# Two DMA queues instead of one for the weights of the adaLN modulation

## The chip, the cores and the metric

The kernel runs on one core of a Trainium2 chip. Its time is device time in microseconds (us) of one execution; the profile's times are counted from the start of the span, the first instruction of the program.

## The reference

Two layers of a hybrid decoder: a Mamba-2 branch and a chunked gated MLP, merged by learned gates, then a dense SwiGLU in the first layer and a mixture of eight experts in the second. 256 prompt tokens and 8 sample tokens go through at once. Every layer scales, shifts and gates with vectors that come from a conditioning input c (one row for the prompt, one for each sample, 9 in all). That product is what the change touches:

```python
for l in range(DEPTH):                                  # DEPTH = 2
    mod = jax.nn.silu(c) @ W['w_mod'][l] + W['b_mod'][l]        # w_mod[l]: 1024 x 6144, f32
    sh1, sc1, g1, sh2, sc2, g2 = [t[:, None, :] for t in jnp.split(mod, 6, axis=-1)]
    h = rmsnorm(x, W['mix_pre_g'][l]) * (1 + sc1) + sh1
    ...                                                 # the branches
    x = x + g1 * rmsnorm(merged @ W['w_o'][l], W['mix_post_g'][l])
    h = rmsnorm(x, W['ffn_pre_g'][l]) * (1 + sc2) + sh2
    ...                                                 # the feed-forward part
    x = x + g2 * rmsnorm(f, W['ffn_post_g'][l])
```

## The kernel before, in words

All weights stream through SBUF in chunks of 1024 rows by 256 columns of f32, 1 MB each, and each chunk is split in two parts of lower precision: ScalarE copies it to `whi` (rounded), VectorE subtracts that from it to give `wlo`. TensorE multiplies with both parts, so a product keeps f32 accuracy.

The modulation of both layers is the first stage of the program: 2 x 24 = 48 chunks of `w_mod`, numbered 0 to 47. What each engine does for chunk m:

- **SP (SyncE)** fetches it (line 460) into the buffer `raw6[m % 6]`. There are six: `raw01` twice, `raw2`, the tensor `hf` that is used later, and `raw45` twice. Before it overwrites one, it waits until VectorE has split the chunk that lay there, m-6 (`lo_ready`, line 459). The first six need no wait.
- **ScalarE** waits for the transfer (`raw_full[m % 6]`) and until TensorE has finished chunk m-3 (`w_used`), and writes `whi[m % 3]` (line 1104; for chunk 0 line 1108). After that it copies the product of chunk m-2 out of PSUM (`mod_rows`, line 1091).
- **VectorE** writes `wlo[m % 3]` (line 1476), and copies the finished columns of chunk m-4 to `mod` (line 1483).
- **TensorE** does 16 matrix products with 256 columns (lines 679 and 680) and then four small ones that fold the parts of chunk m-2 together (line 669).

Semaphores alone set the order between engines; on each engine the order is that of the code. The first 24 chunks are written out, two bodies of three chunks to a turn of the six buffers, with other work put between them: constants, transposes ("turns") of parameters, state and x after the chunks 9 to 11, 12 to 14 and 15 to 17, and the first norm of x around chunks 17 to 23. After those there is a loop (`Fori`), and the last six chunks are written out again. SP runs a loop over six chunks from chunk 6 on.

GpSimd's own DMA queue loads parameters, the prompt, the samples and small tables in the same first 30 us. After chunk 47 SP goes on with the columns of `w_in` (line 285) through two of the buffers.

Of the kernel before, what the change touches and what calls it, by code (L numbers as in the profile page):

```python
# [11 lines left out]
P = 128  # L12
MT = 2
CW = MT * P
# [21 lines left out]
def hybrid_ssd_chunkmlp_moe_step(nc, A, O):  # L36
# [12 lines left out]
    L = A["w_in"].shape[0]  # L49
    T = S + B  # L50
    KT = D // P
# [16 lines left out]
    R3 = 3  # L68
# [13 lines left out]
    n = q = 0  # L82
# [8 lines left out]
    R6 = 2 * R3  # L91
    M6 = n // R6
    for l in range(L):
        for name in ("xbc", "dt", "v", "u", "z", "ga", "gb"):
            k = IN_CHUNKS.get(name, 1)
# [28 lines left out]
    with ctx:  # L124
        def sb(name, shape, dt=F32, where=ctx):
# [107 lines left out]
        raw6 = raw + [b[:, 0:KT * CW].rearrange("p (k c) -> p k c", k=KT)  # L233
                      for b in (hf[:, :, :].rearrange("p k t -> p (k t)"), raw45[:, 0], raw45[:, 1])]
# [22 lines left out]
        sem = {s: ctx.enter_context(nc.semaphore(s)) for s in SEMAPHORES}  # L257
        raw_full = [sem[f"raw_full{s}"] for s in range(R6)]
# [16 lines left out]
        def loop(eng, count, body, peel=0):  # L275
            for i in range(peel):
                body(i)
            if count > peel:
                with eng.Fori(0, count - peel) as i:
                    body(i + peel)  # L280


        def load(sp, n, slot, dst_cols, src, nk=KT):
            sp.wait_ge(sem["lo_ready"], n - 1)
            sp.dma_start(raw[slot][:, 0:nk, 0:dst_cols], src).then_inc(raw_full[slot], 16)
# [5 lines left out]
        def load_phase(sp, key, w, col0, count):  # L291
            n0 = N0[key]
            wv = w.rearrange("(k p) m -> p k m", p=P)

            def body(i):
                for c in range(2):
                    a = sp.snap(col0 + CW * c + 2 * CW * i)
                    load(sp, n0 + c + 2 * i, (n0 + c) % 2, CW, wv[:, :, bass.ds(a, CW)])
            loop(sp, count // 2, body)
# [17 lines left out]
        def in_ring(j, half):  # L317

            return (SN * half + j) % R6, (SN * half + j) // R6
# [22 lines left out]
        def crowded(eng):  # L342

            eng.wait_ge(sem["flag_ready"], 1)
            return eng.value_load(flag[0:1, 0:1]) > 0
# [100 lines left out]
        @block.sync  # L446
        def _(sp):
            sp.wait_ge(sem["ctok_zero"], 1)
            sp.dma_start(ctok[0:1, :], A["c_prompt"]).then_inc(sem["c_in"], 16)
            sp.dma_start(ctok[1:1 + B, :], A["c_sample"]).then_inc(sem["c_in"], 16)  # L450
            per = 6 * KT // MT
            for l in range(L):
                wv = A["w_mod"][l].rearrange("(k p) m -> p k m", p=P)

                def body(i):
                    for c in range(R6):
                        a = sp.snap(R6 * CW * i + CW * c)
                        if not (isinstance(i, int) and l == 0):
                            sp.wait_ge(sem["lo_ready"], l * per + c - R6 + 1 + R6 * i)
                        sp.dma_start(raw6[c], wv[:, :, bass.ds(a, CW)]).then_inc(raw_full[c], 16)  # L460
                loop(sp, per // R6, body, 1 if l == 0 else 0)
            for l in range(L):
                load_phase(sp, ("xbc", l), A["w_in"][l], IN_COL["xbc"], IN_CHUNKS["xbc"])
                n = N0["dt", l]
                load(sp, n, n % 2, H, A["w_in"][l].rearrange("(k p) m -> p k m", p=P)[:, :, D + CD:D + CD + H])
                for name in ("v", "u", "z", "ga", "gb"):
                    load_phase(sp, (name, l), A["w_in"][l], IN_COL[name], IN_CHUNKS[name])
                for name, w in (("cmlp_out", A["w_cmlp_out"]), ("ssd_out", A["w_ssd_out"]), ("w_o", A["w_o"])):
                    load_phase(sp, (name, l), w[l], 0, KT // MT)

                def expert(e, wg, wu, wd):
                    n0 = N0["gu", l]
                    gv, uv = (w.rearrange("(k p) m -> p k m", p=P) for w in (wg, wu))
                    dv = wd.rearrange("(k p) m -> p k m", p=P)

                    def gates(i):
                        a = sp.snap(CW * i)
                        for c, w in enumerate((gv, uv)):
                            load(sp, n0 + c + 2 * i + EN * e, (n0 + c) % 2, CW, w[:, :, bass.ds(a, CW)])
                    with sp.Fori(0, FT // MT) as i:  # L480
                        gates(i)
                    n1 = N0["wd", l]

                    def downs(i):
                        for g in range(2):
                            a = sp.snap(2 * CW * i + g * CW)
                            for s, (k0, nk) in enumerate(KG):
                                c = g * len(KG) + s
                                load(sp, n1 + c + 2 * len(KG) * i + EN * e, (n1 + c) % 2, CW,
                                     dv[:, k0:k0 + nk, bass.ds(a, CW)], nk)  # L490
                    with sp.Fori(0, KT // MT // 2) as i:
                        downs(i)

                if l % 2 == 0:
                    expert(0, A["ffn_wg"][l // 2], A["ffn_wu"][l // 2], A["ffn_wd"][l // 2])
                    continue
                with sp.If(crowded(sp)):
                    with sp.Fori(0, E) as e:
                        expert(e, A["exp_wg"][l // 2, e], A["exp_wu"][l // 2, e], A["exp_wd"][l // 2, e])
                with sp.Else():  # L500
                    def fetch_expert(half, two, last):
                        e = sp.snap(2 * two + half)
                        gv, uv = (w[l // 2, e].rearrange("(k p) m -> p k m", p=P) for w in (A["exp_wg"], A["exp_wu"]))
                        dv = A["exp_wd"][l // 2, e].rearrange("(d k p) m -> d p k m", k=DK, p=P)

                        def fetch(j, b, src, shape=lambda raw: raw):
                            slot, turn = in_ring(j, half)
                            if turn == 0 and slot == R3:
                                sp.wait_ge(sem["h_turned"], 3)
                            sp.wait_ge(sem["lo_ready"], NX + j - R6 + 1 + SN * half + 2 * SN * two + R6 * b)  # L510
                            sp.dma_start(shape(raw6[slot]), src).then_inc(raw_full[slot], 16)

                        def pair(b, q):
                            a = sp.snap(CW * R3 * b + CW * q)
                            for c, w in enumerate((gv, uv)):
                                fetch(2 * q + c, b, w[:, :, bass.ds(a, CW)])
                        pairs(sp, pair)
                        for d in range(FD):
                            fetch(2 * FP + d, 0, dv[d], lambda raw: raw.rearrange("p k c -> p (k c)").rearrange(
                                "p (k m) -> p k m", k=DK))  # L520
                    by_twos(sp, fetch_expert)
# [536 lines left out]
        def _(act):  # L1058
# [27 lines left out]
            def mod_rows(m, c):  # L1086

                act.wait_ge(sem["w_used"], m + 1)
                if not isinstance(m, int) or m >= R3:
                    act.wait_ge(sem["folded"], m - 2)  # L1090
                act.activation(mtok[0:CL + NC, c, :], acc[0:CL + NC, c, 0:CW], ACT.Copy).then_inc(sem["mt_ready"], 1)

            NM = N0["xbc", 0]

            def mod_body(i, half, last=False):

                first = isinstance(i, int) and i == 0 and half == 0
                for c in range(R3):
                    m = R3 * half + c + 1
                    if not (last and c == R3 - 1):  # L1100
                        act.wait_ge(raw_full[m % R6], 16 * (m // R6 + 1) + 16 * i)
                        if not (first and c < 2):
                            act.wait_ge(sem["w_used"], m - R3 + 1 + R6 * i)
                        act.activation(whi[m % R3], raw6[m % R6], ACT.Copy).then_inc(sem["hi_ready"], 1)
                    if not (first and c == 0):
                        mod_rows(R6 * i + R3 * half + c - 1, (c - 1) % R3)
            act.wait_ge(raw_full[0], 16)
            act.activation(whi[0], raw[0], ACT.Copy).then_inc(sem["hi_ready"], 1)
            for b in range(MOD_PEEL):
# [15 lines left out]
            for l in range(L):  # L1125
# [78 lines left out]
                n = N0["cmlp_out", l]  # L1204
# [788 lines left out]
```

## Time and profile before

| | |
|---|---|
| time, median of 3 runs | 2124.11 us (2120.57 to 2131.53) |
| the profiled execution | 2128.61 us, its span 2126.9 us |
| TensorE (PE) busy in the span | 1906.1 us, 90% |
| VectorE (DVE) | 1455.9 us, 68% |
| ScalarE (ACT) | 1111.1 us, 52% |
| hardware DMA queue q1 | 441.65 MB, 63.4% of 16 engines |
| software DMA queue q0 (GpSimd's) | 21.94 MB, 3.3% |
| mean granted clock of TensorE | 0.919 of full speed |

The stage that the change touches is the first 8% of the span, and the shares above are those of the whole program. So the stage's own rows have to be read: when each chunk is issued, when it lands, when it is split. A row of ScalarE that ends with "<-DMA raw<-in_w_mod_dram" was ready and waited for the transfer: its start is the landing.

### The profile page before, as it was taken

To read this page: it belongs to the slowest core of one execution; us is meant where nothing else is said; L and a number is where in the kernel's file an instruction comes from. 1 tells how busy PE (TensorE), PEld (TensorE's weight loads), DVE (VectorE), ACT (ScalarE), POOL (GpSimd) and SP (SyncE) were. 2 spreads that over 40 slices of the span, in tenths; PEclk is the share of its full clock that TensorE was granted. 3 is DMA by queue.
4 is the path that set the end of the run, shared out by engine and by line. 5 is a ranking of instruction groups with operands and counts; after the bars stand their busy time and mean duration, and the time that the engine had idled before them with its cause. 6 is when DMAs were issued, how large, how long until landed. Compare 5 with 4: busy or idle time off the path is not lost.

```text
span 2126.9 us, 34205 instructions
## 1 busy us (share of the span) xinstructions
PE 1906.1 (90%) x13176; PEld 1764.4 (83%) x13176; DVE 1455.9 (68%) x1709; ACT 1111.1 (52%) x1070; POOL 63.4 (3%) x97
## 2 busy tenths in 40 slices
PE   6998999878699959998977799999999899999995
PEld 5888998778699959987866598979898898889894
DVE  5695678375545455685675488877887787868785
ACT  5674456143344334462432376756766576657672
POOL 4000002000000000011000000000000000000000
PEclk8999999688899989997887599999999999999997
DMA  9994647214255535554130599988999799979990
GB/s 310 318 321 155 195 134 241 77 60 132 90 182 170 173 94 157 173 188 149 60 109 20 179 337 321 343 284 266 359 306 322 233 358 306 341 235 356 299 357 38
DMA packets 379511, 465.02 MB, mean 219 GB/s; under 512 B 10419, under 2 KB 351619, under 8 KB 379394
## 3 DMA queue, kind: packets, MB, share of 16 engines
q1 hardware_dynamic: 372370, 441.65, 63.4%
q0 software_dynamic: 7040, 21.94, 3.3%
q8 instruction: 73, 1.20, 0.2%
q14 instruction: 28, 0.23, 0.0%
HBM read 452.84 MB, written 10.92 MB: 218 GB/s over the span
## 4 chain that ended last, share of the span: by engine, by line
PE 79%; DVE 10%; ACT 4%; DMA 3%; issue 2%; SPq 0%; DVEq 0%; POOL 0%; ACTq 0%; POOLq 0%
PE acc L367 9%; PE acc L368 8%; PE acc L369 8%; PE acc L991 8%; PE acc L992 8%; PE acc L993 8%; PE acc L1024 3%; PE acc L1026 3%; PE acc L1025 3%; PE ms L956 2%; PE acc L679 2%; PE ms L615 2%; PE acc L680 2%; DVE wlo L311 1%; PE acc L1038 1%
## 5 line engine op out<-in xcount | busy, mean ns | idle before, releaser
L331 DVE TENSOR_TENSOR wlo<-raw,whi 128x2048 fp32r<-128x2048 f32 x220 | 503.7, 2291 | 125.3 <-ACT whi L326 124.9
L367 PE MATMUL acc<-xhi,whi 128*128 128x264 f32 x1584 | 470.8, 297 | 64.8 <-DVE xlo L1409 46.7
L326 ACT ACTIVATE whi<-raw 128x2048 fp32r<-128x2048 f32 x220 | 420.9, 1913 | 109.3 <-PE acc L1026 74.7
L369 PE MATMUL acc<-xhi,wlo 128*128 128x264 f32 x1584 | 462.8, 292 | 0.0
L368 PE MATMUL acc<-xlo,whi 128*128 128x264 f32 x1584 | 462.5, 292 | 0.0
L991 PE MATMUL acc<-whi,hghi 128*128 128x256 f32 x1408 | 407.8, 290 | 8.2 <-DVE wlo L331 6.1
L311 DVE TENSOR_TENSOR wlo<-raw,whi 128x2048 fp32r<-128x2048 f32 x112 | 256.7, 2292 | 219.1 <-ACT whi L306 218.8
L993 PE MATMUL acc<-whi,hglo 128*128 128x256 f32 x1408 | 400.0, 284 | 0.0
L992 PE MATMUL acc<-wlo,hghi 128*128 128x256 f32 x1408 | 399.6, 284 | 0.0
L367 PEld LDWEIGHTS acc<-xhi,whi 128*128 128x128 f32 x1584 | 313.4, 198 | 76.7 <-issue 60.3
L368 PEld LDWEIGHTS acc<-xlo,whi 128*128 128x128 f32 x1584 | 313.4, 198 | 0.2
L369 PEld LDWEIGHTS acc<-xhi,wlo 128*128 128x128 f32 x1584 | 311.4, 197 | 0.0
L991 PEld LDWEIGHTS acc<-whi,hghi 128*128 128x128 f32 x1408 | 269.7, 192 | 10.5 <-DVE wlo L331 6.6
L992 PEld LDWEIGHTS acc<-wlo,hghi 128*128 128x128 f32 x1408 | 269.5, 191 | 0.0
L993 PEld LDWEIGHTS acc<-whi,hglo 128*128 128x128 f32 x1408 | 268.2, 190 | 0.0
L306 ACT ACTIVATE whi<-raw 128x2048 fp32r<-128x2048 f32 x112 | 214.7, 1917 | 68.5 <-PE acc L369 65.5
L1024 PE MATMUL acc<-whi,gthi 128*128 128x512 f32 x352 | 141.6, 402 | 0.8 <-DVE wlo L331 0.8
L1025 PE MATMUL acc<-wlo,gthi 128*128 128x512 f32 x352 | 139.2, 395 | 0.0
L1026 PE MATMUL acc<-whi,gtlo 128*128 128x512 f32 x352 | 139.0, 395 | 0.0
L331 DVE TENSOR_TENSOR wlo<-hf,whi 128x2048 fp32r<-128x2048 f32 x44 | 100.9, 2293 | 45.6 <-ACT whi L326 45.6
L679 PE MATMUL acc<-whi,cst 128*128 128x256 f32 x384 | 106.3, 311 | 22.0 <-DVE wlo L1476 22.0
L326 ACT ACTIVATE whi<-hf 128x2048 fp32r<-128x2048 f32 x44 | 84.3, 1916 | 53.8 <-PE acc L993 44.6
(353 smaller groups left out, 2552.3 us busy)
## 6 DMA issues: line engine op xcount, KB each, us to landing
raw<-in_exp_wd_dram SPq DMA_DIRECT2D x76, 1024.0 KB, 5.2
raw<-in_exp_wg_dram SPq DMA_DIRECT2D x72, 1024.0 KB, 6.0
raw<-in_exp_wu_dram SPq DMA_DIRECT2D x72, 1024.0 KB, 6.3
raw<-in_w_in_dram SPq DMA_DIRECT2D x52, 1024.0 KB, 5.3
raw<-in_w_mod_dram SPq DMA_DIRECT2D x40, 1024.0 KB, 10.4
hf<-in_exp_wu_dram SPq DMA_DIRECT2D x16, 1024.0 KB, 6.6
hf<-in_exp_wg_dram SPq DMA_DIRECT2D x16, 1024.0 KB, 5.8
hf<-in_exp_wd_dram SPq DMA_DIRECT2D x12, 1024.0 KB, 5.0
```

Of the source, the lines that this page charges most:

```text
L306: act.activation(whi[slot], raw[slot], ACT.Copy).then_inc(sem["hi_ready"], 1)
L311: dve.tensor_tensor(wlo[slot], raw[slot], whi[slot].bitcast(F32), ALU.subtract) \
L326: act.activation(whi[j % R3], raw6[slot], ACT.Copy).then_inc(sem["hi_ready"], 1)
L331: dve.tensor_tensor(wlo[j % R3], raw6[slot], whi[j % R3].bitcast(F32), ALU.subtract) \
L367: pe.matmul(out, a, hi(k), start=first and k == 0, stop=False)
L368: pe.matmul(out, a, lo(k), start=False, stop=False)
L369: ins = pe.matmul(out, b, hi(k), start=False, stop=last and k == nk - 1)
L991: pe.matmul(out, hghi[:, k, half, :], whi[s][:, k, :], start=k == 0, stop=False)
L992: pe.matmul(out, hghi[:, k, half, :], wlo[s][:, k, :], start=False, stop=False)
L993: ins = pe.matmul(out, hglo[:, k, half, :], whi[s][:, k, :], start=False, stop=k == KT - 1)
L1024: pe.matmul(out, hi, wh[:, cols], start=d == 0 and k == 0, stop=False)
L1025: pe.matmul(out, hi, wl[:, cols], start=False, stop=False)
```

## The change

Of the 48 fetches SP keeps the even ones and chunk 1. The other 23, chunks 3, 5, ... 47, are issued by ScalarE on its own DMA queue. Chunk 3 is issued before the split of chunk 0; after that the new function `fetch` is called right behind the split of each even chunk m, and fetches m+3. It has the same wait for the buffer as SP had (`lo_ready`). Destinations, sizes and semaphores of the transfers are the same.

```diff
                 def body(i):
                     for c in range(R6):
+                        first = isinstance(i, int) and l == 0
+                        if c % 2 and not (first and c == 1):
+                            continue
                         a = sp.snap(R6 * CW * i + CW * c)
-                        if not (isinstance(i, int) and l == 0):
+                        if not first:
                             sp.wait_ge(sem["lo_ready"], l * per + c - R6 + 1 + R6 * i)
                         sp.dma_start(raw6[c], wv[:, :, bass.ds(a, CW)]).then_inc(raw_full[c], 16)
                 loop(sp, per // R6, body, 1 if l == 0 else 0)
...
+            def fetch(m, i):
+
+                per = 6 * KT // MT
+                n = m + R6 * i
+                l = n // per if isinstance(n, int) else L - 1
+                if not isinstance(n, int) or n >= R6:
+                    act.wait_ge(sem["lo_ready"], n - R6 + 1)
+                a = CW * n - CW * per * l
+                src = A["w_mod"][l].rearrange("(k p) m -> p k m", p=P)
+                a = a if isinstance(a, int) else act.snap(a)
+                act.dma_start(raw6[m % R6], src[:, :, bass.ds(a, CW)]).then_inc(raw_full[m % R6], 16)
+
             def mod_body(i, half, last=False):
...
                         act.activation(whi[m % R3], raw6[m % R6], ACT.Copy).then_inc(sem["hi_ready"], 1)
+                    if m % 2 == 0 and not (last and m + R3 >= R6):
+                        fetch(m + R3, i)
                     if not (first and c == 0):
                         mod_rows(R6 * i + R3 * half + c - 1, (c - 1) % R3)
+            fetch(3, 0)
             act.wait_ge(raw_full[0], 16)
```

ScalarE's first chunks (0 to 5), before; `whi` rows are splits, `sgb<-acc` rows are the copies out of PSUM:

```order
L1083 ACTIVATE cst<-ms 128x8x10
L1108 ACTIVATE whi01<-raw01 128x2048
L1104 ACTIVATE whi01<-raw01 128x2048
L1104 ACTIVATE whi2<-raw2 128x2048
L1091 ACTIVATE sgb<-acc 42x256
L1104 ACTIVATE whi01<-hf 128x2048
L1091 ACTIVATE sgb<-acc 42x256
L1104 ACTIVATE whi01<-raw45 128x2048
L1091 ACTIVATE sgb<-acc 42x256
L1104 ACTIVATE whi2<-raw45 128x2048
```

and now, the same place on ScalarE, where line 1108 has become that of the fetch:

```order
L1086 ACTIVATE cst<-ms 128x8x10
L1108 DMA hf<-in_w_mod_dram 128x8x256
L1126 ACTIVATE whi01<-raw01 128x2048
L1119 ACTIVATE whi01<-raw01 128x2048
L1119 ACTIVATE whi2<-raw2 128x2048
L1108 DMA raw45<-in_w_mod_dram 128x8x256
L1094 ACTIVATE sgb<-acc 42x256
L1119 ACTIVATE whi01<-hf 128x2048
L1094 ACTIVATE sgb<-acc 42x256
L1119 ACTIVATE whi01<-raw45 128x2048
L1108 DMA raw01<-in_w_mod_dram 128x8x256
L1094 ACTIVATE sgb<-acc 42x256
```

Chunk 3's fetch stands ahead of the first split, chunk 5's behind that of chunk 2, chunk 7's behind that of chunk 4. On SP the head of the program was, before, the first six chunks and then a loop over all six buffers:

```order
L460 DMA raw01<-in_w_mod_dram 128x8x256 x2
L460 DMA raw2<-in_w_mod_dram 128x8x256
L460 DMA hf<-in_w_mod_dram 128x8x256
L460 DMA raw45<-in_w_mod_dram 128x8x256 x2
L279 UNCONDITIONAL_BRANCH
```

and SP's head now has the chunks 0, 1, 2 and 4, with a loop over three buffers behind it:

```order
L463 DMA raw01<-in_w_mod_dram 128x8x256 x2
L463 DMA raw2<-in_w_mod_dram 128x8x256
L463 DMA raw45<-in_w_mod_dram 128x8x256
L279 UNCONDITIONAL_BRANCH
```

Chunk 3 (`hf`) and chunk 5 (the second `raw45`) have left SP, as have the odd ones of the loop, so chunk 6 now follows chunk 4 on SP's queue.

## Rows read from the trace of the kernel before

**Rows 1.** Chain of waits, first 190 us and 164 to 176: start, us, what.

```profile
11.27 19.11 DMA raw<-in_w_mod_dram
...
34.70 0.58 PE acc L679
...
115.61 0.54 PE ms L669 x4
...
165.86 0.32 PE acc L679
...
170.52 0.54 PE ms L669 x4
...
173.16 1.45 PE ms L669 x12
```

**Rows 2.** Timeline of ScalarE, 7 to 40 us: start, us, instruction, [idle before, its end].

```profile
21.05 1.91 ACT L1104 ACTIVATE whi<-raw 128x2048 fp32r<-128x2048 f32 x1 [0.97 <-DMA raw<-in_w_mod_dram]
...
30.41 1.91 ACT L1104 ACTIVATE whi<-raw 128x2048 fp32r<-128x2048 f32 x1 [7.18 <-DMA raw<-in_w_mod_dram]
...
33.32 1.91 ACT L1104 ACTIVATE whi<-raw 128x2048 fp32r<-128x2048 f32 x1 [0.73 <-DMA raw<-in_w_mod_dram]
```

**Rows 3.** DMA queues, 20 to 26 us: packets, MB, share of the 16 engines.

```profile
q0 software_dynamic: 404, 1.35, 68.7%
q1 hardware_dynamic: 615, 0.62, 37.5%
```

**Rows 4.** Stretches: us, PE, PEld, DVE, ACT, POOL busy, TensorE's clock, DMA, GB/s.

```profile
18.00:31.00 13.00, 8.03 (x61) 7.34 (x60) 5.35 (x4) 4.84 (x5) 5.86 (x11) 0.95 1.10 307
31.00:40.00 9.00, 5.30 (x23) 5.05 (x24) 6.48 (x5) 6.70 (x7) 0.00 (x0) 0.50 1.09 349
104.00:116.00 12.00, 8.78 (x59) 8.27 (x57) 11.54 (x9) 7.60 (x9) 0.00 (x0) 0.86 0.55 178
```

**Rows 5.** Timeline of SP's DMA issues, chunks 31 and 32.

```profile
112.26 0.37 SPq L460 DMA_DIRECT2D raw<-in_w_mod_dram  x1
114.54 0.37 SPq L460 DMA_DIRECT2D raw<-in_w_mod_dram  x1
```

**Rows 6.** Timeline of ScalarE, splits of the chunks 28, 30, 33, 45, 47.

```profile
115.92 1.90 ACT L1104 ACTIVATE whi<-raw 128x2048 fp32r<-128x2048 f32 x1
...
121.19 1.91 ACT L1104 ACTIVATE whi<-raw 128x2048 fp32r<-128x2048 f32 x1
...
129.11 1.91 ACT L1104 ACTIVATE whi<-hf 128x2048 fp32r<-128x2048 f32 x1
...
160.65 1.93 ACT L1104 ACTIVATE whi<-hf 128x2048 fp32r<-128x2048 f32 x1
...
166.53 1.92 ACT L1104 ACTIVATE whi<-raw 128x2048 fp32r<-128x2048 f32 x1 [0.69 <-DMA raw<-in_w_mod_dram]
```

**Rows 7.** Line 460's issues (ns min/median/max), and SP's timeline, chunks 1 to 3.

```profile
L460 SPq DMA_DIRECT2D raw<-in_w_mod_dram x40: 372/1339/8105, 2.8 to 154.6; - x40
...
3.23 0.58 SPq L460 DMA_DIRECT2D raw<-in_w_mod_dram  x1
3.85 1.46 SPq L460 DMA_DIRECT2D raw<-in_w_mod_dram  x1
5.35 2.81 SPq L460 DMA_DIRECT2D hf<-in_w_mod_dram  x1
```

**Rows 8.** Groups of ScalarE's instructions, first 174 us: busy us, mean ns | idle before.

```profile
L1104 ACT ACTIVATE whi<-raw 128x2048 fp32r<-128x2048 f32 x39 | 74.4, 1907 | 14.9 <-DMA raw<-in_w_mod_dram 14.9
L1091 ACT ACTIVATE sgb<-acc 42x256 f32<-42x256 f32 x48 | 17.9, 374 | 34.4 <-PE acc L680 34.1
```

**Rows 9.** Timeline of VectorE, the lower halves of the chunks 0 and 45.

```profile
9.98 2.29 DVE L1476 TENSOR_TENSOR wlo<-raw,whi 128x2048 fp32r<-128x2048 f32 x1 [2.49 <-ACT whi L1108]
...
162.61 2.29 DVE L1476 TENSOR_TENSOR wlo<-hf,whi 128x2048 fp32r<-128x2048 f32 x1 [0.50 <-ACT whi L1104]
```

**Rows 10.** DMA issues, 105.2 to 105.5 us: one issue, KB, us to landing.

```profile
raw<-in_w_mod_dram SPq DMA_DIRECT2D x1, 1024.0 KB, 5.2
```

## What I expected

> **What bounds the kernel now.** I number the 48 weight chunks of the modulation 0 to 47, in their order; those in the buffer hf are 3, 9, 15, ... 45. The stage ends at 173.16 us plus 1.45 us of folds [rows 1], 8% of the span; nothing else is touched, so I read only it. First the chain of waits: it starts on the transfer of chunk 5, issued at 11.27 and 19.11 us in flight, goes through its two splits, and from 34.70 on is almost always TensorE [rows 1]. ScalarE's timeline shows why: chunk 4 has landed at 21.05, chunk 5 only at 30.41 after 7.18 us of idling, chunk 6 at 33.32 [rows 2]. The view of the DMA queues tells what lay between: from 20 to 26 us GpSimd's queue (q0) moved 1.35 MB and SP's (q1) 0.62 MB [rows 3]. Queues share the engines; the one that is behind isn't waited for.
>
> Then the stretches. A chunk is 1.049 MB; at 349 GB/s, what SP's queue reaches whenever it is full [rows 4], that is 3.00 us. TensorE takes 2.62 us a chunk where it is never kept waiting: the 22 fold rows from 115.61 to 170.52 are 21 steps, 54.91 us [rows 1]. So it can overtake the DMA, and what saves it is the stock of six buffers. From 104 to 116 us the DMA is only 55% busy [rows 4]: VectorE is busy 11.54 of these 12 us, with the first norm beside the splits, so buffers come free late. SP issues chunk 31 only at 112.26, 32 at 114.54 [rows 5]. From 112.26 on the DMA has 17 chunks to bring without a pause; the last lands just at 166.53, where ScalarE has waited 0.69 us for it [rows 6], and TensorE still doesn't wait. Both ends of the stage thus hang on the order and the time of the transfers.
>
> **The change, part by part.** SP loses 23 of its 48 issues, ScalarE gets 23 (3, 5, ... 47; chunk 1 stays). Bytes and destinations are the same.
>
> *Issue time.* SP's 40 issues outside hf last 0.372 to 8.105 us, the median 1.34. At the start, with one chunk queued before it an issue lasts 0.58, with two 1.46, with three 2.81 [rows 7]; so the long ones are a full queue. ScalarE's queue holds at most one chunk when the next is issued (chunk m+1 when it issues m+3, as m has landed), so I take 0.6 us, between 0.37 and, were it blocked like SP, 2.8. It lies on the sequencer under the split just started, 1.91 us long [rows 8]; ScalarE's two jobs take 1.91 + 0.37 = 2.28 us of each 2.62 [rows 8]. Cost 0. The added wait asks that chunk m-3 has been split; the split of m has itself waited until TensorE finished with m-3. It is always over; the folds' copies queued behind it lose nothing. SP's shorter blocking is worth 0: nobody waits for SP's issue as such.
>
> *When it is issued.* SP issues chunk n when VectorE has split n-6. ScalarE issues it when TensorE has *finished* n-6, since that releases the split of n-3. Example: SP issues 31 at 112.26, so 25 is split by then; the split of 28, behind which ScalarE would issue it, starts at 115.92 [rows 5, 6]. So odd chunks start 3.7 us later. Where a stock lies ready that costs nothing. After the pause at 104 to 112 it does: the first issue is then chunk 32 at 114.54, and the stream of 17 chunks begins 114.54 - 112.26 = 2.3 us later.
>
> *In what order they land.* With both queues filled I take equal halves: 6.0 us for a chunk in each. The bounds are all for the earlier issue and all for the later; the nearest row is rows 3, where neither queue got all.
> Early: chunk 6 is issued by SP at 12.3, when VectorE has split chunk 0 (9.98 + 2.29 [rows 9]); chunk 5 by ScalarE only after chunk 2 has landed, two chunk times before chunk 4's 21.05, so about 15 [rows 2]. They share, and 5 lands with 6, at 33.3 instead of 30.4. TensorE is idle for 5, and from there the chain is its own [rows 1]: **+2.9 us** (0 if chunk 5 keeps its place).
> Late: an issue alone takes 5.2 us to land [rows 10], 2.2 more than its transfer. Chunk 32 transfers from 116.7, chunk 31 from 118.1. 32 is alone for 1.4 us, is done at 121.4; 31 has more than half then and is done at 123.0, before its split (two chunk times ahead of that of 33, at about 123.9 [rows 6]). 34 (issued at 120.31 as now) and 33 (with the split of 30, 121.19 [rows 6]) share from 123.4: 34 is done at 128.1, 33 at 129.4, against a split at 129.11 [rows 6]. From there each odd chunk comes 6.0 us after the last, and TensorE wants one each 5.26 us (129.11 to 160.65 is six pairs [rows 6]). 45 would land at 165.4; but the even queue is empty from 164.1, so at 164.8, 4.1 us after its present split at 160.65. Its lower half is finished at 162.61 + 2.29 = 164.90 now and its products begin at 165.86 [rows 1, 9], so 1.0 us is slack: 3.1 us, rounded up for the switch, **+3.2 us**. Chunk 47 at 167.8 has time behind 46 and doesn't add.
>
> The sum is +6.1 us: 2128.6 becomes 2134.7 for the profiled execution. That one lies 4.5 us above the median of the three runs, 2124.11, so I forecast **2130 us**, +0.3%.
>
> **Rivals.**
> 1. *Transfers in the order of issue* (an engine finishes the older chunk first). Then chunk 5 loses little and the late stream is 2.3 us behind: chunk 47 lands at 168.8, and as its split waits for it already, I give it no slack. +2.3, 2126 us. For it: the one-queue landings are spaced evenly. Against: rows 3.
> 2. *No change at all*: 2124 us. If the DMA is shared in favour of whoever is needed, or the stock is larger than I think after the pause. The Trainium skill, "DMA: Bandwidth & Descriptors", section "Issuing engines are not separate DMA queues", says that DMAs of all engines interleave on the same 16 engines and that several issuers save only the sequencer's time. By that rule alone the change is worth 0, since rows 7's issue time isn't waited for; the trace agrees on the first half (rows 3), and no run yet has two hardware queues.
> 3. *Weights win against GpSimd's loads.* With two queues against one, chunk 5 could land as if alone, at 21.05 + 3.0 = 24.0: 6.4 us earlier; its work starts that much earlier, if the late term vanishes too, 2118 us. For it: q0 had 68.7% of the engines' time against q1's 37.5% in its burst [rows 3], a share that a second weight queue may press down. Against: chunk 6 shares the gain, and the DMA is full until both are through.
> 4. *Two queues move fewer bytes.* With two queues side by side I have 307 GB/s, from 18 to 31 us [rows 4], or 3.42 us a chunk. On 17 late and some 6 early chunks 0.42 us each is 9.7: with the forecast's 6.1, 2140 us. Against: q0's packets there are of other sizes.
> 5. *ScalarE's issue blocks* as SP's did. It decides from about 1.91 + 2 x (2.62 - 2.28) = 2.6 us an issue, the cover of one split and the spare time of a pair. At 2.8 us it costs 0.2 each, 4 to 5 over 22, and one blocked through GpSimd's burst (8.105 [rows 7]) another 6: 2141 us with the forecast's terms. Against: its queue is short.
>
> **How the numbers follow.** Forecast 0.45, rival 1 0.19, 2 0.13, 3 0.06, 4 0.09, 5 0.08. Half a per cent, about what a measurement of this kernel can tell from no change, is 10.6 us. Rivals 4 and 5 are over it (0.17), and a tail of the forecast (lateness that adds up, a slower clock for TensorE in the new gaps; it ran at 0.50 of its clock, 1.2 GHz, from 31 to 40 us after the idle time before chunk 5 [rows 2, 4]) adds 0.03. Rival 3 misses it by 4 us; with the scatter of runs (2120.57 to 2131.53) faster gets 0.05. The remaining 0.75 is no change. The range 2119 to 2141 reaches from rival 3 to rival 5 and holds what the scatter does to the middle ones; the forecast's own range is 2125 to 2135.
>
> **What would show it.** Right: chunk 5's split starts near 33 us beside chunk 6's; ScalarE's issues are about 0.4 to 0.6 us; SP's are seldom over 1.5; between 112 and 170 us ScalarE waits for DMA at odd chunks, more each time; the stage's last folds start near 179. Wrong: the rate of the two queues together differs from 349 GB/s; ScalarE's issues last over 2 us; chunk 5 lands before 30; the folds end no later than 174.6.

## Result: 8.9 us slower, and the profile after

| | before | changed |
|---|---|---|
| median of 20 runs each | 2126.07 us (2117.01 to 2137.13) | 2137.26 us (2128.37 to 2143.12) |
| span of the profiled execution | 2126.9 us | 2136.8 us |
| last folds of the modulation start at | 173.16 us [rows 1] | 178.30 us |
| busy time of TensorE | 1906.1 us (90%) | 1906.2 us (89%) |

The measured ratio is 1.0042, with a 95% interval from 1.0027 to 1.0058: 8.9 us slower (5.7 to 12.3 us on 2126; the two medians alone lie 11.2 us apart, 0.53%). The forecast was +6.1 us, 2130 us, which is less than half a per cent. The measured point lies inside that half per cent, the upper end of its interval just outside. 2137 us is inside the range of 2119 to 2141, but above the forecast's own range of 2125 to 2135. Of the 7.3 us between it and 2130, 2.0 are the kernel before, whose median is 2126.07 in 20 runs and was 2124.11 in the three that the forecast started from. The sign and the mechanism were right; both terms of the sum came out too small.

The chain of waits after, from the page's chain in order of time (start us, us, what), answers to [rows 1]. It now has two late transfers where before it was TensorE's own:

```profile
16.96 17.33 DMA raw<-in_w_mod_dram
...
38.61 0.58 PE acc L682
...
125.94 11.90 DMA raw<-in_w_mod_dram
...
149.81 11.09 DMA raw<-in_w_mod_dram
...
178.30 1.45 PE ms L672 x12
```

16.96 is ScalarE's issue of chunk 5, 125.94 that of chunk 35, 149.81 that of chunk 43.

ScalarE's timeline at the start answers to [rows 2] (start us, us, instruction, [idle before, what ended it]; ACTq is its sequencer, which issues the fetches). The rows are the split of chunk 2, the fetch of chunk 5 behind it, and the splits of 4, 5 and 6:

```profile
16.96 1.91 ACT L1119 ACTIVATE whi<-raw 128x2048 fp32r<-128x2048 f32 x1 [3.78 <-DMA raw<-in_w_mod_dram]
16.96 0.38 ACTq L1108 DMA_DIRECT2D raw<-in_w_mod_dram  x1
...
21.14 1.91 ACT L1119 ACTIVATE whi<-raw 128x2048 fp32r<-128x2048 f32 x1
...
34.32 1.91 ACT L1119 ACTIVATE whi<-raw 128x2048 fp32r<-128x2048 f32 x1 [9.88 <-DMA raw<-in_w_mod_dram]
...
36.40 1.90 ACT L1119 ACTIVATE whi<-raw 128x2048 fp32r<-128x2048 f32 x1
```

Chunk 5's split starts at 34.32 instead of 30.41, and chunk 6 doesn't wait at all: it had landed at 32.79, ahead of chunk 5. The order of arrival has turned round.

The same timeline late in the stage answers to [rows 6]: the splits of 28, 31, 33, 35, 43 and 45, the fetch of 33, and the copy of the last product out of PSUM, which I use below as the mark of the stage's end (0.1 us behind the start of the last folds):

```profile
115.39 1.90 ACT L1119 ACTIVATE whi<-raw 128x2048 fp32r<-128x2048 f32 x1
...
120.69 0.38 ACTq L1108 DMA_DIRECT2D hf<-in_w_mod_dram  x1
...
123.40 1.92 ACT L1119 ACTIVATE whi<-raw 128x2048 fp32r<-128x2048 f32 x1
...
131.84 1.91 ACT L1119 ACTIVATE whi<-hf 128x2048 fp32r<-128x2048 f32 x1 [3.15 <-DMA hf<-in_w_mod_dram]
...
137.86 1.92 ACT L1119 ACTIVATE whi<-raw 128x2048 fp32r<-128x2048 f32 x1 [1.78 <-DMA raw<-in_w_mod_dram]
...
160.93 1.91 ACT L1119 ACTIVATE whi<-raw 128x2048 fp32r<-128x2048 f32 x1 [1.78 <-DMA raw<-in_w_mod_dram]
...
166.61 1.92 ACT L1119 ACTIVATE whi<-hf 128x2048 fp32r<-128x2048 f32 x1 [1.44 <-DMA hf<-in_w_mod_dram]
...
178.34 0.38 ACT L1094 ACTIVATE sgb<-acc 42x256 f32<-42x256 f32 x1 [2.27 <-PE acc L683]
```

From chunk 33 to 45 every odd chunk's split waits for its transfer, and no even one's does. From chunk 28 (115.39 against 115.92 [rows 6]) to chunk 31 (123.40 against 123.89) the changed kernel is 0.5 us ahead of the one before: in this trace it has regained the early delay. At chunk 33 it is 2.7 us behind, at 45 6.0.

The stretches of the changed kernel (us, length, then busy time of PE, PEld, DVE, ACT, POOL, TensorE's clock, DMA, GB/s); the first answers to [rows 4]:

```profile
104.00:116.00 12.00, 8.78 (x57) 8.25 (x56) 11.54 (x10) 7.49 (x9) 0.00 (x0) 0.86 0.65 205
116.00:136.00 20.00, 17.95 (x139) 16.80 (x137) 14.23 (x14) 14.68 (x14) 0.00 (x0) 1.00 1.08 348
136.00:155.00 19.00, 17.82 (x137) 16.65 (x137) 16.26 (x15) 13.03 (x14) 0.00 (x0) 1.00 1.05 338
155.00:168.00 13.00, 11.30 (x86) 10.53 (x86) 9.54 (x10) 9.78 (x9) 0.00 (x0) 1.00 1.02 325
```

And the same view of the kernel before, where it was not shown yet:

```profile
116.00:136.00 20.00, 20.00 (x155) 18.90 (x155) 17.43 (x16) 17.09 (x16) 0.00 (x0) 1.00 1.09 350
136.00:155.00 19.00, 19.00 (x147) 17.80 (x147) 17.16 (x15) 15.70 (x16) 0.00 (x0) 1.00 1.10 348
155.00:168.00 13.00, 13.00 (x101) 12.23 (x101) 11.41 (x10) 10.56 (x10) 0.00 (x0) 1.00 0.83 263
```

TensorE, which had been busy every microsecond of 116 to 155, is idle for 2.05 + 1.18 us of it. The rate is 348 GB/s at first, against 350 with one queue, and 338 against 348 from 136 to 155. The last row can't be compared: with one queue the chunks have all landed by 166.5, with two they haven't.

How long an issue lasts on either sequencer (line, engine, operation, count: ns min/median/max, first and last start us):

```profile
L1108 ACTq DMA_DIRECT2D raw<-in_w_mod_dram x15: 374/384/449, 17.0 to 161.5; - x15
```

```profile
L463 SPq DMA_DIRECT2D raw<-in_w_mod_dram x25: 372/373/2956, 2.8 to 155.3; - x25
```

Compared with [rows 7], SP's median has gone from 1.34 to 0.37 us, and ScalarE never takes over 0.45. The sequencers were relieved, and it bought nothing.

### The profile page after: what moved, and what is told of

Read it like the earlier page. It is cut to its first block, busy times and chain, and to the rows that moved or that the text cites. A ratio compares the mean times of both kernels' runs of the same rounds, so it can differ in the third digit from the quotient of the medians.

```text
span 2136.8 us, 34162 instructions
## 1 busy us (share of the span) xinstructions
PE 1906.2 (89%) x13176; PEld 1763.3 (83%) x13176; DVE 1453.9 (68%) x1709; ACT 1108.7 (52%) x1070; POOL 63.3 (3%) x97
## 4 chain that ended last, share of the span: by engine, by line
PE 77%; DVE 11%; DMA 5%; ACT 4%; issue 3%; DVEq 0%; POOL 0%; ACTq 0%; SPq 0%; POOLq 0%
PE acc L367 9%; PE acc L368 8%; PE acc L369 8%; PE acc L994 8%; PE acc L995 8%; PE acc L996 8%; PE acc L1027 3%; PE acc L1029 3%; PE acc L1028 3%; DMA raw<-in_w_mod_dram 2%; PE ms L959 2%; PE ms L618 2%; PE acc L682 2%; PE acc L683 1%; PE acc L1041 1%
## 5 line engine op out<-in xcount | busy, mean ns | idle before, releaser
L331 DVE TENSOR_TENSOR wlo<-raw,whi 128x2048 fp32r<-128x2048 f32 x220 | 503.7, 2291 | 126.8 <-ACT whi L326 126.8
L311 DVE TENSOR_TENSOR wlo<-raw,whi 128x2048 fp32r<-128x2048 f32 x112 | 256.7, 2292 | 225.3 <-ACT whi L306 225.1
L1494 DVE TENSOR_TENSOR wlo<-raw,whi 128x2048 fp32r<-128x2048 f32 x40 | 91.5, 2288 | 33.6 <-ACT whi L1119 30.8
```

Source lines behind the costliest of these rows:

```text
L311: dve.tensor_tensor(wlo[slot], raw[slot], whi[slot].bitcast(F32), ALU.subtract) \
L331: dve.tensor_tensor(wlo[j % R3], raw6[slot], whi[j % R3].bitcast(F32), ALU.subtract) \
```

## Experiments

**How I compare traces.** A single trace moves by more than the effect: the kernel before, profiled again, had a span of 2139.4 us against 2126.9. So beside the times I use a stretch inside the trace, from the start of the split of chunk 31 to the start of the last folds. In it TensorE ran at full clock in all kernels told below but one. It is 49.20 us before (123.89 to 173.09) and 54.83 after (123.40 to 178.23; the folds' first instruction begins 0.07 us ahead of the chain's rows). That is the late term: +5.6 us. I took up this measure after the first results, so the expectations below mostly name the start of the folds, and I give that too where the two differ.

**The two kernels profiled again** (unchanged code).

> The changed kernel once more, for a second trace. Theory (the late loss is the order of the transfers, the early loss meets a clock of TensorE that differs from run to run): from the split of chunk 29 to the last folds again 60 us (60.2 in the first trace, 54.5 before); chunk 5 again at 34 to 35; chunk 19 split anywhere from 82 to 89 (83.1 in the first trace). Rival (the give-back of the early delay belongs to the change): chunk 19 split again at 83 to 84.

> The kernel before once more, for a second trace. Theory: chunk 5 at 30.4, from the split of chunk 29 to the last folds 54.5 us again; chunk 19 split anywhere from 80 to 87 (84.0 in the first trace), as TensorE's stretches at 1.2 GHz fall differently. Rival (the clock's stretches belong to the kernel): 84 again within 0.5.

One time each: 2140.45 and 2141.16 us. The changed kernel again: chunk 5's split at 34.73, from chunk 31 to the folds 54.66 us (128.21 to 182.87), and 60.0 from chunk 29, 60.2 the first time. (The kernel of the run with late loads and two queues, below, has the same late part: 53.91 us.) The kernel before again: from chunk 29 56.5 us where I had expected 54.5 as in the first trace. The stretches say why; here they are of the second trace of before,

```profile
114.20:127.40 13.20, 12.66 (x55) 12.16 (x56) 9.67 (x9) 4.36 (x4) 0.00 (x0) 0.50 0.92 297
128.00:175.00 47.00, 47.00 (x362) 44.24 (x361) 41.14 (x36) 39.45 (x37) 0.00 (x0) 1.00 0.92 292
```

and of the first:

```profile
114.20:127.40 13.20, 13.20 (x100) 12.43 (x99) 11.26 (x11) 10.06 (x10) 0.00 (x0) 0.97 1.09 353
```

TensorE ran at 0.50 of its clock (1.2 GHz) from 114.2 to 127.4, and did 55 matmuls where the first trace did 100. From chunk 31 on the two traces agree: 49.21 and 49.20 us. So the loss in the stretch (+5.6 and +5.5, +4.7 with late loads) is a property of the change, and what lies before it depends on where the clock falls. In the changed kernel's second trace chunk 19 was split at 88.26, in the first at 83.13 (before: 84.00, 84.27): the early delay was regained once and kept once. The kernel before thus met its rival's mark (84 again within 0.5), which the theory's range also held; that the stretches of low clock belong to the kernel is still not so, as the two traces differ from 114 to 127 us.

**Issue time put back: ScalarE fetches four ahead.** Odd chunk n is issued behind the split of n-4 instead of n-3, to bring it near the time at which SP issued it.

```diff
-                    if m % 2 == 0 and not (last and m + R3 >= R6):
-                        fetch(m + R3, i)
+                    if m % 2 == 1 and not (isinstance(i, int) and m + 4 + R6 * i >= NM):
+                        fetch(m + 4, i)
```

> Both queues stay, but ScalarE fetches each odd chunk behind the split of the chunk four before it, not three, so that it waits for the buffer itself and issues when SP would have. Late issue theory (the odd chunks start too late and the stock of six buffers is effectively smaller): the loss at the stage's end goes. Last folds at 173 to 174 us (before 173.2, changed kernel 178.3), chunk 33 split at about 129, chunk 45 at about 161. Rival, the equal halves alone (two queues make each odd chunk come 6 us after the one before it, whenever it is issued): last folds stay at 177 to 179, chunk 45 split at 165 to 167. Chunk 5 should land near 31 by the first, near 33 to 34 by the second.

2132.43 us, ratio to before 1.0015 (0.9992 to 1.0038). Chunk 5 landed at 30.51, as before; but chunk 4 landed at 28.76 instead of 21.02, and chunk 6 at 35.96 instead of 33.30, so the lateness moved to the even chunks. ScalarE's timeline, the fetch of 33, the splits of 31 and 45 and the last copy, and VectorE's lower half of chunk 27:

```profile
116.53 0.38 ACTq L1108 DMA_DIRECT2D hf<-in_w_mod_dram  x1
...
121.87 1.92 ACT L1119 ACTIVATE whi<-raw 128x2048 fp32r<-128x2048 f32 x1
...
162.06 1.92 ACT L1119 ACTIVATE whi<-hf 128x2048 fp32r<-128x2048 f32 x1 [1.78 <-DMA hf<-in_w_mod_dram]
...
173.83 0.38 ACT L1094 ACTIVATE sgb<-acc 42x256 f32<-42x256 f32 x1 [2.27 <-PE acc L683]
```

```profile
112.32 2.28 DVE L1494 TENSOR_TENSOR wlo<-hf,whi 128x2048 fp32r<-128x2048 f32 x1
```

The folds start at 173.72, where the late issue theory had them. But chunk 31 is split 2.0 us earlier than before, and the stretch is 51.85 us: 2.65 over before, 3.0 under the changed kernel. These 2.65 us are not the second queue's alone, as the issues were not all on time. The buffer of 33 was free when chunk 27 was done at 114.60, and 33 went out at 116.53, since the split of n-4 has a wait for TensorE of its own. From 33 on the odd chunks are issued 0.9 to 2.0 us after their buffers came free; in the changed kernel it is 2.4 to 4.7, with SP before 0.2 to 0.4.

**Late issue alone: one queue.** The kernel before, but SP waits for an odd chunk until TensorE, not VectorE, is done with the buffer.

```diff
-                            sp.wait_ge(sem["lo_ready"], l * per + c - R6 + 1 + R6 * i)
+                            sp.wait_ge(sem["w_used" if c % 2 else "lo_ready"], l * per + c - R6 + 1 + R6 * i)
```

> All chunks on SP's queue as before, but each odd chunk from 7 on waits until TensorE has finished with the chunk that lay in its buffer, as it in effect does in the changed kernel, instead of until VectorE has split it. Late issue theory: 2 to 3 us are lost behind the pause at 104 to 112 us, last folds at 175 to 176.5, and the early part is as before (chunk 5 lands at 30.4). If the late issue were all of it: last folds at 178 to 179. Rival, the halves alone: nothing is lost, 173 to 173.5, since one queue brings the chunks in order.

2128.38 us, ratio 0.9993 (0.9974 to 1.0012). The splits of 31 and 47 and the last copy:

```profile
121.56 1.92 ACT L1104 ACTIVATE whi<-raw 128x2048 fp32r<-128x2048 f32 x1
...
166.87 1.92 ACT L1104 ACTIVATE whi<-raw 128x2048 fp32r<-128x2048 f32 x1 [0.76 <-DMA raw<-in_w_mod_dram]
...
173.38 0.38 ACT L1091 ACTIVATE sgb<-acc 42x256 f32<-42x256 f32 x1 [2.64 <-PE acc L680]
```

The folds start at 173.28, which is the rival's mark (173 to 173.5) and not the theory's (175 to 176.5). But chunk 31 is split at 121.56, 2.3 us earlier than before, and the stretch is 51.72 us, 2.5 over before; the last splits now all wait for DMA, each 3.0 us behind the one before. The time doesn't show these 2.5 us (its interval reaches from -5.5 to +2.6). The edit also delays more than I meant: SP issues in order, so the even chunk behind each odd one waits too. Chunk 32 goes out 2.25 us after its buffer is free, and the stream of 17 chunks starts 8.1 us ahead of the split of 31, where it is 9.5 in the changed kernel and 11.6 before. The two costs, 2.65 and 2.5, come near the 5.6 of the changed kernel, but as neither is one cause alone, and each is from one trace, this doesn't prove that they add.

**Half the change each.** Odd chunks on ScalarE only in the second layer (chunks 25 and up), or only in the first.

```diff
-                        if c % 2 and not (first and c == 1):
+                        if c % 2 and l == 1:
...
-                    if m % 2 == 0 and not (last and m + R3 >= R6):
+                    if m % 2 == 0 and not (last and m + R3 >= R6) \
+                            and (not isinstance(i, int) or m + R3 + R6 * i >= NM // 2):
...
-            fetch(3, 0)
```

```diff
-                        if c % 2 and not (first and c == 1):
+                        if c % 2 and l == 0 and not (first and c == 1):
...
-                    if m % 2 == 0 and not (last and m + R3 >= R6):
+                    if m % 2 == 0 and isinstance(i, int) and m + R3 + R6 * i < NM // 2:
```

> Only the odd chunks of the second layer, 25 to 47, go over ScalarE's queue; the first 24 chunks are all fetched by SP as before. Theory (the early loss is given back by 83 us, the late one is all that stays): chunk 5 lands at 30.4, chunk 33 is split near 132, last folds at 178 to 179.5, time +5 to +6 us against before. Rival (an early delay lasts, or the two queues only hurt together with the early change): last folds at 173 to 175.

> Only the odd chunks of the first layer, 3 to 23, go over ScalarE's queue; the second layer's are all fetched by SP as before. Theory: chunk 5 lands at 34.3, four us late, but TensorE has caught up by 83 us, since it then runs the chunks behind it at 2.4 GHz; last folds at 172.3 to 173.5, time 0 against before within 3 us. Rival (the early delay lasts): last folds at 176 to 177.

The second layer alone: 2135.78 us, ratio 1.0037 (1.0016 to 1.0058), +7.9 us (3.4 to 12.4). Its trace shows less than its time: the stretch is 52.27 us, +3.1, but TensorE ran at 1.2 GHz from 116.8 to 126.6 just ahead of it (44 matmuls in 9.8 us), and the DMA built up a stock meanwhile. For the same reason the folds start late, at 182.28 where I had expected 178 to 179.5. The first layer alone: 2131.89 us, ratio 1.0017 (0.9996 to 1.0038). Its timeline, chunks 5, 31 and the last copy:

```profile
34.86 1.91 ACT L1119 ACTIVATE whi<-raw 128x2048 fp32r<-128x2048 f32 x1 [8.87 <-DMA raw<-in_w_mod_dram]
...
128.94 1.92 ACT L1119 ACTIVATE whi<-raw 128x2048 fp32r<-128x2048 f32 x1
...
178.23 0.38 ACT L1094 ACTIVATE sgb<-acc 42x256 f32<-42x256 f32 x1 [2.27 <-PE acc L683]
```

Its late stretch is 49.19 us, no loss at all. Chunk 5 is 4.5 us late, and chunk 19, split at 88.82, still 4.8. From the changed kernel's first trace I had expected the early delay to be regained; it wasn't, and the folds start at 178.13, not at 172.3 to 173.5. Halves of the change cost +3.6 (-0.9 to 8.1) and +7.9 us, which with these intervals is compatible with the whole's 8.9, but doesn't tell which half weighs more. Their traces do show where the late loss comes from: the second layer's chunks.

**GpSimd's loads later.** Rivals 3 and 1 differ on whether chunk 5 is late for GpSimd's burst or for its place. Here GpSimd waits until chunk 9's lower half is done before it loads x and what follows; first in the kernel before, then in the changed one.

```diff
+            pool.wait_ge(sem["lo_ready"], 10)
```

> The kernel before (one queue), but GpSimd loads the prompt and everything behind it only when ten chunks have been split, so its burst no longer falls between the chunks 4 and 5. Theory (chunk 5 is late because the burst shares the engines with it): chunk 5 lands near 24 to 25 instead of 30.4, and TensorE keeps 3 to 6 us of that to the stage's end: last folds at 167 to 170 (before 173.2), time 0.15 to 0.3% less. Rival (the transfers as a whole bound the first 57 us, and what is gained at chunk 5 is lost at chunk 12): chunk 5 at 24, last folds at 172 to 174, no change in time.

> The changed kernel with the same late loads of GpSimd. Theory (chunk 5 is issued behind chunk 6 and shares the engines with it in equal halves): chunk 5 lands with chunk 6 near 27, 3 us after the chunk 5 of the one-queue kernel with late loads. Rival (it is late only by GpSimd's burst, against which two queues are weak): both land chunk 5 at the same time.

With one queue: 2126.86 us, ratio 0.9992 (0.9973 to 1.0011). The splits of 5, 12 and 13:

```profile
26.06 1.91 ACT L1105 ACTIVATE whi<-raw 128x2048 fp32r<-128x2048 f32 x1 [0.76 <-DMA raw<-in_w_mod_dram]
...
47.16 1.91 ACT L1105 ACTIVATE whi<-raw 128x2048 fp32r<-128x2048 f32 x1 [0.83 <-DMA raw<-in_w_mod_dram]
...
54.30 1.91 ACT L1105 ACTIVATE whi<-raw 128x2048 fp32r<-128x2048 f32 x1 [4.97 <-DMA raw<-in_w_mod_dram]
```

Chunk 5 comes 4.35 us earlier, chunk 12 4.3 (51.49 before), and at chunk 13 it is all lost again in one wait of 4.97 us (54.41 before). It fits that the bytes of both queues have to come by then, in whatever order. The folds start at 178.42, past both expectations, in a trace with TensorE at 0.50 of its clock from 54.6 to 71.2 us. With two queues and late loads, one time, 2128.9 us, chunk 5:

```profile
29.19 1.91 ACT L1120 ACTIVATE whi<-raw 128x2048 fp32r<-128x2048 f32 x1 [3.17 <-DMA raw<-in_w_mod_dram]
```

That is 3.1 us behind the 26.06 of one queue, with no burst in the way. So chunk 5 is late by its place behind and beside chunk 6, and rival 3 is gone.

**The last odd chunks back on SP.** Chunks 43, 45 and 47 go back to SP, in the changed kernel and in the one that fetches four ahead.

```diff
-                        if c % 2 and not (first and c == 1):
+                        if c % 2 and not (first and c == 1) and not (l == 1 and i == 3):
...
-                    if m % 2 == 0 and not (last and m + R3 >= R6):
+                    if m % 2 == 0 and not (isinstance(i, int) and m + R3 + R6 * i >= NM - 5):
...
```

For this the loop of SP over the second layer and one more turn of ScalarE's are written out (not shown). In the kernel that fetches four ahead the last line has `m % 2 == 1`, as above.

> The changed kernel, but the last three odd chunks, 43, 45 and 47, are fetched by SP again, in order with 42, 44 and 46; the rest is as changed. Measured from the split of chunk 31 to the last folds, where TensorE's clock is full (49.2 us in both traces of before, 54.8 and 54.7 in those of the changed kernel). Theory (the two queues bring an odd chunk together with the even one behind it, and the landing of chunk 45, 11.6 us before the last folds, sets the end): in order, chunk 47 sets the end instead, some 6.5 us before it, and the stretch falls to 52 to 53. Rival (only the late start of the stream counts, or a lower rate): 54 to 55 as in the changed kernel.

> The kernel with odd chunks fetched four ahead by ScalarE, and 43, 45 and 47 again by SP. Theory (the late issue and the order are two parts, 2.5 and 2.7 us, and this takes both away at the stage's end): from the split of chunk 31 to the last folds 49.2 to 50.3 us, as before the change; the same kernel without the last three on SP took 51.9. Rival: 51.5 to 52.5.

Three ahead, one time, 2139.52 us: the stretch is 53.76 us, between the two expectations, but TensorE's clock fell inside it:

```profile
147.00:153.60 6.60, 6.60 (x30) 6.12 (x30) 5.31 (x5) 4.29 (x5) 0.00 (x0) 0.50 1.10 348
```

30 matmuls in 6.6 us, where full clock does some 51 (155 in 20 us): its stretch tells nothing. Four ahead, one time, 2124.29 us: the splits of 31 and 47 and the last copy,

```profile
123.66 1.92 ACT L1119 ACTIVATE whi<-raw 128x2048 fp32r<-128x2048 f32 x1
...
167.73 1.91 ACT L1119 ACTIVATE whi<-raw 128x2048 fp32r<-128x2048 f32 x1 [0.64 <-DMA raw<-in_w_mod_dram]
...
174.24 0.38 ACT L1094 ACTIVATE sgb<-acc 42x256 f32<-42x256 f32 x1 [2.52 <-PE acc L683]
```

The stretch is 50.47 us, 1.4 less than with ScalarE to the end, and just over the 49.2 to 50.3 that I had expected: three chunks in order on one queue, issued as soon as their buffers are free, regain half of the 2.65 us, by one trace of each.

## Why the prediction was right, and which terms were too small

**Issue time, right.** It cost nothing: 0.37 to 0.45 us an issue on ScalarE, under a split of 1.9. Rival 5 needed 2.6.

**Chunk 5 lands with chunk 6, right; its term was mis-sized.** One step ahead of it I overlooked that chunk 2 shares with chunk 3, the first on ScalarE's queue: it landed at 16.94, not at 14.41 as before, so chunk 5 was issued at 16.96 and not at about 15. Predicted 33.3 and +2.9; it landed at 34.30, 34.70, 34.84 and 34.70 in the four traces with this start (changed, changed again, first layer alone, tail on SP), +3.9 to +4.5. Beside GpSimd's burst, from 20 to 26 us, SP's queue got 0.52 MB and ScalarE's 0.27; after it the two did share in halves, as the DMA queues of the changed kernel from 30 to 42 us show (queue, packets, MB, share of the engines; q10 is ScalarE's):

```profile
q10 hardware_dynamic: 2029, 2.05, 53.3%
q1 hardware_dynamic: 2042, 2.06, 53.0%
```

What I missed is in the landing marks. The trace records sixteen for each transfer, and a split can start only at the last. For chunk 5 fifteen of them were there at 33.28, my 33.3; the sixteenth came at 34.30. With GpSimd's loads later it came 0.02 us behind the fifteenth (29.15, 29.17), so this 1.0 us goes with the burst.

**From there "the chain is its own", half right.** The early delay of 4 us was kept in three of these four traces (chunk 19 at 88.26, 88.82 and 88.39) and regained in one (83.13). I read that one as the clock's doing, though no run sets the clock by itself: from 30 to 84 us TensorE's mean granted clock was 0.94 in the trace that regained it, and 0.80 to 0.82 in the three that kept it and in both of before.

**Late issue, right.** I let the stream start 2.3 us later; counted from the split of 31 it started 2.14 and 2.25 us later in the two traces of the changed kernel. That 2.5 us were lost on one queue is no measurement of these 2.3: there the stream started 3.5 us later, and then took 53.4 us where it takes 54.3 before.

**Halves for the late chunks: right; the length of the stream failed in size.** I had +3.2 for late issue and sharing together; it is 5.6, 2.4 more. I let chunk 33 land at 129.4 and 45 at 164.8; they landed at 131.82 and 166.59. The bytes went as I said: from 123.06, when chunk 31 was in, to 131.82 the two queues again moved halves,

```profile
q10 hardware_dynamic: 1534, 1.55, 55.7%
q1 hardware_dynamic: 1492, 1.50, 53.0%
```

but q10's 1.55 MB are half a chunk more than chunk 33's 1.05: most engines had passed on to chunk 35 while a part of 33 was still missing. Where the 2.4 us lie is seen from the split of chunk 31, as the stretch is counted (us, from the traces; the predicted row is the prediction's times less 123.89):

```
                   first of 17 issued   45 lands   47 lands
before                         -11.64      36.73      42.62
predicted                       -9.35      40.9       43.9
changed                         -9.50      43.19      46.04
changed, again                  -9.39      43.02      45.81
four ahead                     -11.66      40.17      43.71
one queue, late                 -8.12      39.34      45.29
```

With one queue chunk 45 lands 5.9 us ahead of 47, two chunk times. With halves it was to be 3.0, and it is 2.8: this part was right. What was too short is the stream from its first issue to the landing of 47, which I put at 53.3 us and which took 55.5 and 55.2. Of the missing 2.3 and 1.9 us, 1.0 is not the change's: by my steps the kernel before would have ended its stream at 112.26 + 2.2 + 17 x 3.00 = 165.5, and it ended at 166.5. I had taken the first chunk's landing from a chunk alone (5.2 us), and chunk 31, with 32 close behind it, took 6.2. The other 1.3 and 0.9 us came with the second queue. In the first trace a part of that is a dip: the split of 34 stands in line behind 33's, so chunk 40 can be issued only at 138.53, and meanwhile most engines have run dry. The DMA of the changed kernel from 136 to 140 us:

```profile
DMA packets 1238, 1.24 MB, mean 310 GB/s; under 512 B 29, under 2 KB 1238, under 8 KB 1238
```

The second trace has no such dip and loses 5.5 us all the same. The 40 us from the split of 31, in the changed kernel, again, and before:

```profile
123.40:163.40 40.00, 35.73 (x274) 33.47 (x274) 30.22 (x27) 28.29 (x27) 0.00 (x0) 1.00 1.07 344
128.21:168.21 40.00, 36.26 (x277) 33.91 (x276) 30.63 (x27) 28.60 (x27) 0.00 (x0) 1.00 1.09 347
123.89:163.89 40.00, 40.00 (x307) 37.68 (x307) 36.24 (x31) 33.36 (x31) 0.00 (x0) 1.00 1.10 348
```

So rival 4's lower rate did not come (it had 307 GB/s), and even the first trace's dip is worth some 0.5 us of the 40. The marks of single transfers (us, from the traces) show what else two queues do:

```
                              first    8th     15th    last
chunk 33, before              122.87  123.11  123.99  124.48
chunk 33, changed             127.49  127.75  129.07  131.82
chunk 33, changed, again      132.35  132.70  133.85  135.47
chunk 45, before              159.01  159.25  160.13  160.63
chunk 45, one queue, late     160.30  160.55  160.81  160.90
chunk 45, changed             164.31  164.63  165.07  166.59
chunk 45, changed, again      168.35  168.99  170.46  171.23
chunk 45, four ahead          158.78  159.84  161.10  162.03
```

For the odd chunks from 33 to 45 the first and the last mark lie 0.5 to 1.6 us apart with one queue, and 2.3 to 4.3 in the two traces of the changed kernel (0.5 to 1.5 in the trace of the second layer alone). How much of the loss this spread makes isn't shown: the eighth mark of chunk 45 is 2.0 and 2.2 us ahead of the last in the changed kernel, but 1.4 before, and no run removed the spread alone. That two queues for the second layer's chunks cost time in the stretch is measured: 5.6 and 5.5 us in the changed kernel, 3.1 with the second layer alone, nothing with the first alone. The shares of late issue, order and spread in it are read from traces, and argued.

The end itself went as the steps said: chunk 45's lower half is done at 168.56 + 2.29 = 170.85, its products begin at 170.99, and the folds come 7.3 us later, as before (165.86 to 173.16 [rows 1]).

**Rivals 1 and 2.** By rival 1 an engine would have finished chunk 34 (issued at 119.77) before it gave time to 33 (issued at 120.69). But from 123.06, when 31 had landed, to 128.57, when 34 did, ScalarE's queue moved the larger share,

```profile
q10 hardware_dynamic: 1003, 1.01, 57.7%
q1 hardware_dynamic: 905, 0.91, 50.3%
```

and the stretch lost 5.6 us, not 2.3. The order of landings alone doesn't tell, as from chunk 31 on it is that of the issues. No change is out by the interval, 1.0027 to 1.0058. The rule of the Trainium skill that spoke for it ("DMA: Bandwidth & Descriptors", "Issuing engines are not separate DMA queues") holds as far as it goes: the bytes do share the same engines, and full queues moved no more of them (350 and 348 GB/s from 116 to 136 us). But what an issuer changes is not only its own time. It changes which chunk comes first.

**The sum.** 5.6 late, and some 4 early in three traces of four and nothing in the fourth, is 5.6 to 10 us, against 8.9 measured. That both terms were short in the same direction and the result still lay in the range is owed to the range's width. What lies behind the stage takes 1948.4 to 1959.4 us in the twelve traces, in kernels whose code there is the same; I have no cause for that. One sign did not come as I wrote it: ScalarE waits at the odd chunks, but not more each time (3.15 us at 33, 1.44 at 45); the lateness grows, not the single wait.

## What to carry to other kernels

A second DMA queue brings no bytes where the first already keeps the engines full (350 GB/s with one, 348 with two); what it changes is the order, and a consumer that takes chunks in a fixed order pays for each one that shares with its successor. Ask also what the new issuer waits for: an engine that issues behind its own work does so when a later event has passed than the old one, and that shortens the look-ahead of a ring of buffers just when it has run empty. And for a few microseconds in 2100, compare a stretch of the trace at one clock, and the runs; two single traces of one kernel differed by 12.5 us.

## What the runs showed of the hardware

- Two hardware queues that are both full shared the engines in halves: 2.05 and 2.06 MB in 12 us. Beside the burst of GpSimd's queue they did not: 0.52 and 0.27 MB in 6 us.
- Sixteen marks tell of a transfer's landing, and with two queues they drift apart: for the odd chunks from 33 to 45 up to 4.3 us between the first and the last in the changed kernel, up to 1.6 with one. An average rate of 348 GB/s hid that the last sixteenth of a chunk came 2.75 us after the fifteenth.
- An early gain of 4.35 us, got by moving another queue's loads, was paid back in one wait 28 us later.
